# Interleaving the expert stage by half units, and one tile at a time on TensorE

### What is the reference?

```python
def moe(h, w_router, b_router, w_gate, b_gate, w_up, b_up, w_down, b_down):
    ...
    top_val, top_idx = lax.top_k(logits, TOP_K)
    weights = jax.nn.softmax(top_val, axis=-1)
    ...
    g = lax.ragged_dot(xs, w_gate, sizes) + b_gate[e_sorted]
    u = lax.ragged_dot(xs, w_up, sizes) + b_up[e_sorted]
    g = jnp.minimum(g, SWIGLU_LIMIT)
    u = jnp.clip(u, -SWIGLU_LIMIT, SWIGLU_LIMIT)
    a = (u + 1.0) * (g * jax.nn.sigmoid(SWIGLU_ALPHA * g))
    ys = lax.ragged_dot(a, w_down, sizes) + b_down[e_sorted]
    ...
    out = jnp.einsum('tk,tkd->td', weights.astype(y.dtype), y)
```

### What was edited?

ScalarE and VectorE now take leads and rests one half unit at a time, with the other work between the halves in another order; the last half unit's lead and rest (unit 5, second tile) stand behind the second sigmoid and the second gating. On TensorE a unit's first tile has its four-byte product and then its nine split products, and then the second tile the same, where before both four-byte products came first; the wait for the split activations stands behind the first four-byte product. The list of an item is copied to a buffer of its own (keep_list) ahead of take_list, and GpSimd waits for an item's output rows only ahead of the next item's.

```diff
 
+                if not (isinstance(w, int) and w == 0):
+                    pool.wait_ge(x_in, 16 * w)
+                    pool.wait_ge(x2_in, 16 * w)
                 pool.dma_start(nxt[:, :], S["list"][bass.ds(w * NT, P), :]).then_inc(list_in, 16)
                 for j in range(GR):
                     pool.dma_start(nxt2[j * NT2:(j + 1) * NT2, :], S["list"][bass.ds(w * NT + P, NT2), :]).then_inc(list2_in, 16)
...
             def body(w, first):
-                pool.wait_ge(cur_ready, w + 1)
+                pool.wait_ge(list_kept, w + 1)
                 pool.wait_ge(xt_ready, 2 * w + 2)
                 if first:
                     pool.wait_ge(x2_ready, 1)
                 fetch(w + 1)
                 pool.wait_ge(y_done, 2 * w + 2)
                 pool.wait_ge(y2_done, w + 1)
+                if not first:
+                    pool.wait_ge(y_out, 32 * w)
                 held(pool, pool_held)
                 nc.gpsimd.indirect_dma_start(out=S["r1"], out_offset=bass.IndirectOffsetOnAxis(ap=cur[:, 1:2].bitcast(U32), axis=0),
                                              in_=y_rows[:, :], in_offset=None, compute_op=ALU.add).then_inc(y_out, 16)
                 nc.gpsimd.indirect_dma_start(out=S["r1"].rearrange("n (g q) -> (n g) q", g=GR),
                                              out_offset=bass.IndirectOffsetOnAxis(ap=at2_u[:, 0:1], axis=0),
                                              in_=y_rows2[:, :], in_offset=None, compute_op=ALU.add).then_inc(y_out, 16)
-                pool.wait_ge(y_out, 32 * (w + 1))
...
         def _(act):
-            def make_leads(w, u):
-                for t in range(2):
-                    h = 2 * u + t
-                    if not (isinstance(w, int) and w == 0 and h < SLOTS):
-                        act.wait_ge(half_free, 12 * w + h - SLOTS + 1)
-                    act.wait_ge(w_in[u][t], 16 * (w + 1))
-                    if u >= 4 and t == 0:
-                        act.wait_ge(w_in[u][1], 16 * (w + 1))
-                    nc.scalar.copy(lead[h % SLOTS], raw(u, t, slice(0, SPLIT))).then_inc(lead_done, 1)
+            def make_lead(w, u, t):
+                h = 2 * u + t
+                if not (isinstance(w, int) and w == 0 and h < SLOTS):
+                    act.wait_ge(half_free, 12 * w + h - SLOTS + 1)
+                act.wait_ge(w_in[u][t], 16 * (w + 1))
+                if u >= 4 and t == 0:
+                    act.wait_ge(w_in[u][1], 16 * (w + 1))
+                nc.scalar.copy(lead[h % SLOTS], raw(u, t, slice(0, SPLIT))).then_inc(lead_done, 1)
...
             def body(w, first):
                 more = item_class(act, w)
                 before = None if first else item_class(act, w - 1)
+                if first:
+                    turned_rows(w)
+                make_lead(w, 0, 0)
                 if not first:
-                    make_leads(w, 0)
                     turned_a(w - 1, 1)
+                make_lead(w, 0, 1)
+                if first:
+                    act.wait_ge(bias_done, 3)
+                else:
                     turned_rows(w)
                     turned_a2(w - 1, before)
-                else:
-                    turned_rows(w)
-                    make_leads(w, 0)
-                    act.wait_ge(bias_done, 3)
-                make_leads(w, 1)
+                make_lead(w, 1, 0)
+                make_lead(w, 1, 1)
                 if not first:
                     weighted_rows(w - 1, before)
                 with act.If(more < 1):
@@ -1572,12 +1578,15 @@
                     act.wait_ge(x2_ready, w + 1)
                     nc.scalar.copy(x2f[:, :, :], psb[6][:, 0:KC * NT2].rearrange("p (k n) -> p k n", n=NT2)).then_inc(x2f_done, 1)
...
                 held(act, act_held)
-                make_leads(w, 2)
-                make_leads(w, 3)
+                make_lead(w, 2, 0)
+                make_lead(w, 2, 1)
+                make_lead(w, 3, 0)
                 sigmoid(w, first, 0)
-                make_leads(w, 4)
+                make_lead(w, 3, 1)
+                make_lead(w, 4, 0)
                 turned_a(w, 0)
-                make_leads(w, 5)
+                make_lead(w, 4, 1)
+                make_lead(w, 5, 0)
                 sigmoid(w, first, 1)
                 with act.If(more < 1):
                     act.sem_inc(s2_done, 1)
@@ -1586,6 +1595,7 @@
                     act.wait_ge(a_done, 2 * w + 2)
                     nc.scalar.activation(s_sb[0:2 * NT2, :], g_sb[0:2 * NT2, :], ACT.Sigmoid, scale=1.702).then_inc(s2_done, 1)
                 held(act, act_held)
+                make_lead(w, 5, 1)
...
-            def make_rests(w, u):
-                for t in range(2):
-                    h = 2 * u + t
-                    dve.wait_ge(lead_done, 12 * w + h + 1)
-                    v.tensor_tensor(rest[h % SLOTS], raw(u, t, slice(0, SPLIT)), lead[h % SLOTS].bitcast(F32), ALU.subtract).then_inc(rest_done, 1)
+            def make_rest(w, u, t):
+                h = 2 * u + t
+                dve.wait_ge(lead_done, 12 * w + h + 1)
+                v.tensor_tensor(rest[h % SLOTS], raw(u, t, slice(0, SPLIT)), lead[h % SLOTS].bitcast(F32), ALU.subtract).then_inc(rest_done, 1)
...
-            def take_list(w, first):
+            def keep_list(w, first):
+
                 dve.wait_ge(list_in, 16 * (w + 1))
                 dve.wait_ge(list2_in, 16 * GR * (w + 1))
+                if not first:
+                    dve.wait_ge(cur_ready, w)
+                v.tensor_copy(kept[:, :].bitcast(U32), nxt[:, :].bitcast(U32))
+                v.tensor_copy(kept2[:, :].bitcast(U32), nxt2[:, :].bitcast(U32)).then_inc(list_kept, 1)
+
+            def take_list(w, first):
                 if not first:
                     dve.wait_ge(y_out, 32 * w)
                     dve.wait_ge(y_done, 2 * w)
                     dve.wait_ge(y2_done, w)
-                v.tensor_copy(cur[:, :].bitcast(U32), nxt[:, :].bitcast(U32))
-                v.tensor_copy(at2[:, :], nxt2[:, 1:2].bitcast(U32)).then_inc(at_step, 1)
+                dve.wait_ge(list_kept, w + 1)
+                v.tensor_copy(cur[:, :].bitcast(U32), kept[:, :].bitcast(U32))
+                v.tensor_copy(at2[:, :], kept2[:, 1:2].bitcast(U32)).then_inc(at_step, 1)
                 dve.wait_ge(at_step, 2 * w + 1)
                 v.scalar_tensor_tensor(at2[:, :], at2[:, :], float(GR), row_e[:, 2:3], ALU.mult, ALU.add).then_inc(at_step, 1)
                 dve.wait_ge(at_step, 2 * w + 2)
                 v.tensor_copy(at2_u[:, :], at2[:, :])
-                v.tensor_copy(cur2[:, :].bitcast(U32), nxt2[:, :].bitcast(U32)).then_inc(cur_ready, 1)
+                v.tensor_copy(cur2[:, :].bitcast(U32), kept2[:, :].bitcast(U32)).then_inc(cur_ready, 1)
...
             def body(w, first):
                 more = item_class(dve, w)
+                if first:
+                    rest_rows(w)
+                make_rest(w, 0, 0)
                 if not first:
-                    make_rests(w, 0)
                     rest_a(w - 1, 1)
-                    rest_rows(w)
+                make_rest(w, 0, 1)
+                if first:
+                    for k in range(TOP):
+                        dve.wait_ge(list_out[k], 16 * TT)
                 else:
                     rest_rows(w)
-                    make_rests(w, 0)
-                    for k in range(TOP):
-                        dve.wait_ge(list_out[k], 16 * TT)
-                make_rests(w, 1)
-                make_rests(w, 2)
+                make_rest(w, 1, 0)
+                keep_list(w, first)
+                make_rest(w, 1, 1)
+                make_rest(w, 2, 0)
                 selectors(w, first)
-                make_rests(w, 3)
+                make_rest(w, 2, 1)
+                make_rest(w, 3, 0)
+                gated(w, first, 0)
+                make_rest(w, 3, 1)
+                make_rest(w, 4, 0)
                 take_list(w, first)
-                gated(w, first, 0)
-                make_rests(w, 4)
                 rest_a(w, 0)
-                make_rests(w, 5)
+                make_rest(w, 4, 1)
+                make_rest(w, 5, 0)
                 gated(w, first, 1)
                 gated_more(w, more)
+                make_rest(w, 5, 1)
...
-            def unit(w, u, whole, l, r_, first_k, to, before=False):
+            def unit(w, u, whole, l, r_, first_k, to, split_done, n, before=False):
 
 
                 for t in range(2):
                     pe.wait_ge(w_in[u][t], 16 * (w + 1))
                 for t in range(2):
+                    h = 2 * u + t
                     last = mm(to[t], whole, raw(u, t, slice(SPLIT, KH)).rearrange("p k n -> p (k n)"), start=first_k, stop=False)
                     if before and t == 0:
                         last.then_inc(unit_free, 1)
-                for t in range(2):
-                    h = 2 * u + t
+                    if t == 0:
+                        pe.wait_ge(split_done, n)
```

(18 more changed lines are left out.)

### What did one profiled run look like?

The page is one execution under the profiler, slowest core; times in us unless marked ns, Lnnn a source line. Parts: engine busy times, 40 slices in busy tenths (PEclk is TensorE's granted clock), DMA queues, the critical chain, the costliest instruction groups (busy, mean ns, idle before and its releaser), DMA issues. The chain is left out here.

```text
span 3048.7 us, 37760 instructions
## 1 busy us (share of the span) xinstructions
PE 2725.3 (89%) x12424; PEld 1760.4 (58%) x12425; DVE 1917.2 (63%) x3197; ACT 1156.0 (38%) x1501; POOL 483.0 (16%) x503
## 2 busy tenths in 40 slices
PE   1887999999999996698999999999999999999968
PEld 1464544444476475365665666666666666666656
DVE  3753589999578656365665656555665656666636
ACT  3201431111234211354554545445554545555522
POOL 0000025110000200411121211112111111211210
PEclk9958999999999897899999999999999999999989
DMA  3353001011100533778796969778787777988742
GB/s 95 49 76 95 28 28 49 28 55 63 56 1 1 162 112 107 224 277 290 264 332 234 353 227 341 251 273 301 283 305 272 270 245 273 330 303 288 244 147 90
DMA packets 277366, 565.60 MB, mean 186 GB/s; under 512 B 48963, under 2 KB 64837, under 8 KB 277285
## 3 DMA queue, kind: packets, MB, share of 16 engines
q1 hardware_dynamic: 239908, 515.50, 48.2%
q0 software_dynamic: 23760, 41.54, 5.9%
q10 hardware_dynamic: 13616, 7.50, 1.1%
HBM read 518.51 MB, written 52.12 MB: 187 GB/s over the span
## 5 line engine op out<-in xcount | busy, mean ns | idle before, releaser
L1508 ACT CAST d_leads<-ring 128x1536 fp32r<-128x1536 f32 x272 | 400.8, 1479 | 510.3 <-PE banks L1838 510.3
L1631 DVE TENSOR_TENSOR rest_y<-ring,d_leads 128x1536 fp32r<-128x1536 f32 x136 | 239.1, 1759 | 286.6 <-ACT d_leads L1508 286.6
L1836 PE MATMUL banks<-d_leads,d_xl 128*128 128x512 f32 x816 | 376.4, 461 | 0.0
L1631 DVE TENSOR_TENSOR d_rests<-ring,d_leads 128x1536 fp32r<-128x1536 f32 x136 | 236.0, 1757 | 202.9 <-ACT d_leads L1508 202.9
L1837 PE MATMUL banks<-d_leads,d_xr 128*128 128x512 f32 x816 | 318.9, 391 | 0.0
L1508 ACT CAST d_leads<-d_w_d 128x1536 fp32r<-128x1536 f32 x136 | 201.2, 1480 | 193.0 <-PE banks L1838 193.0
L1829 PE MATMUL banks<-ring,d_xf 128*128 128x512 f32 x544 | 264.4, 609 | 2.6 <-issue 2.6
L1829 PE MATMUL banks<-d_w_d,d_af 128*128 128x512 f32 x272 | 152.7, 690 | 98.0 <-issue 98.0
L923 PE MATMUL banks<-hT,b_wring 128*128 128x512 f32 x512 | 222.3, 592 | 0.0
L1836 PE MATMUL banks<-d_leads,d_al 128*128 128x512 f32 x408 | 202.5, 496 | 0.0
L1837 PEld LDWEIGHTS banks<-d_leads,d_xr 128*128 128x128 f32 x816 | 154.1, 189 | 61.9 <-issue 33.1
(11 more groups left out here) (412 smaller groups left out, 4805.3 us busy)
## 6 DMA issues: line engine op xcount, KB each, us to landing
ring<-w_gate SPq DMA_DIRECT2D x136, 1024.0 KB, 7.5
ring<-w_up SPq DMA_DIRECT2D x136, 1024.0 KB, 10.0
d_w_d<-w_down SPq DMA_DIRECT2D x136, 1024.0 KB, 7.2
b_wring<-w_in SPq DMA_DIRECT2D x7, 2048.0 KB, 7.7
a_x_all<-x SPq DMA_DIRECT2D x8, 512.0 KB, 11.5
s_mix_s<-b_buf SPq DMA_DIRECT2D x16, 256.0 KB, 2.0
s_gate_a<-b_buf SPq DMA_DIRECT2D x16, 256.0 KB, 2.0
c_gate<-s_gate_a SPq DMA_DIRECT2D x16, 256.0 KB, 2.8
```

The source lines that it names most:

```text
L1508: nc.scalar.copy(lead[h % SLOTS], raw(u, t, slice(0, SPLIT))).then_inc(lead_done, 1)
L1631: v.tensor_tensor(rest[h % SLOTS], raw(u, t, slice(0, SPLIT)), lead[h % SLOTS].bitcast(F32), ALU.subtract).then_inc(rest_done, 1)
L1836: mm(to[t], l[:, k, :], lead[h % SLOTS][:, k, :], start=False, stop=False)
```

### How fast was the old version?

| | before |
|---|---|
| time, median of 3 runs | 3046.3 us (3046.05 to 3054.22) |
| time of the profiled execution | 3050.7 us |
| span of the profiled execution | 3048.7 us |
| TensorE busy over the span | 2725.3 us (89%) |
| TensorE busy from 1600 to 1800 us | 188.1 of 200 us, mean granted clock 0.97 |
| VectorE and ScalarE busy in the same stretch | 118.8 and 99.9 us |
| idle time of TensorE ahead of the down matrix's four-byte products (line 1829) from 1350 to 2950 us | 97.5 us, 34 times, 3.1 us at most |
| distance between the starts of consecutive split products | 0.23 us |

### Faster or slower?

Run time went down by 4.0%.

| | before | after |
|---|---|---|
| median | 3046.18 us (3038.59 to 3054.22, 4 runs) | 2924.28 us (2922.48 to 2926.71, 4 runs) |
| profiled span | 3048.7 us | 2922.3 us |
| expert stage, 33 item intervals | 1578.4 us | 1456.9 us |
| of it, TensorE without work | 99.6 us | 9.5 us |
| of it, TensorE busy | 1478.7 us | 1447.4 us |

The ratio is 0.960, with a 95% interval of 0.9574 to 0.9626: faster by 122 us. An item interval runs from the start of one item's last bias product (line 1916 before, 1941 after) to the same start in the next item. The intervals hold 121.5 us of the 126.4 us between the two spans. Idle time is an interval's length less TensorE's busy time, which is the first number behind the length. An item is narrow when it has at most 128 tokens, and wide when it has up to 32 more. An interval of some 156 products is that of a narrow item, one of some 312 that of a wide one.

The account below looks back on a forecast made before the run. The prediction took TensorE to bound the expert stage and summed 3046 - 70 (idle time won ahead of unit 5) + 43 (extra changes between product kinds) = 3019, say 3020 us, range 2985 to 3050.

Parts of the forecast that it names:

- What bounds the kernel, and where the change acts: Expert stage: TensorE is the bound, busy 188 of 200 us; nearly all the rest is one wait per item before unit 5.
- Idle time won, 70 us: Ahead of unit 5: 1.3 us gained in wide items, 2.5 us in others, about 2.1 on average, 70 us for 33 items.
- No term for the clock: The forecast sum held only idle time won (70 us) and the price of kind changes (43 us), nothing for TensorE's clock.
- Price of a change between four-byte and split products, 0.21 us for a pair and 43 us in all: On TensorE, each unit changes kind twice instead of once; one more pair costs about 0.21 us, 43 us for 204 units.
- The way to a slower time (3077 us): VectorE reaches the activations' rest hardly earlier, winning 30 us, while switches cost 61 us: 3077 us; chance of slower 0.14.
- The list kept apart and the later wait for output rows: The kept list and GpSimd's later wait for output rows were claimed to be off TensorE's path; no size was given.

### Why the time fell by 122 us and not by 27

The main cause of the measured outcome is that TensorE no longer waits 2.8 to 3.1 us ahead of each item's last unit, and that its clock no longer falls behind that wait. The wait was for the rest of the second half of the activations, which VectorE made only behind two subtractions of weights. Most of the gain comes from the order of ScalarE and VectorE: with their new order and GpSimd's alone the kernel took 2959.1 us, against 3048.2. Idle time in the expert stage fell from 99.6 to 9.5 us, 90 us; the full clock gave back some 37 us, as measured with useless products in place of the wait; the extra changes between four-byte and split products took about 10 us. That makes 117 us of the 121.5 us in the stage. The rest is not accounted for one by one.

An item is narrow with at most 128 tokens and wide with more, and an interval runs from the end of one item to the end of the next.

- **What bounds the kernel, and where the change acts: right.** The prediction took TensorE as the bound, and the wait ahead of each item's last unit as nearly its only idle time. It was: of 99.6 us without work in the stage 95.2 us stood there. With one place of the change alone, the copy and the rest of the activations between the two half units of the next item's first unit, the kernel took 2954.9 against 3048.3 us.
- **Idle time won, 70 us: mechanism right, too small.** The prediction took 2.5 us in narrow and 1.3 us in wide items. Measured are 3.0 us (3.02 to 0) and 2.2 us (2.83 to 0.59), and 90 us in all. The lead and rest of the last half unit, which the change puts late, cost less than was set against the gain: in a narrow item of the kernel after both are done before TensorE turns the activations, and ScalarE then waits 1.83 us for TensorE.
- **No term for the clock: the step that failed most.** The prediction added up idle time and the price of changes, with each item at one speed. In the kernel before 21 of 33 intervals had a granted clock of 0.92 to 0.97, and it fell to 0.50, the 1.2 GHz level, for products right behind the wait. With useless products in the place of the wait the clock stayed at 1.00 in 32 of 33 intervals and the time fell by 38 us (3048.2 to 3010.4), with the last unit starting no earlier. The mean clock of 0.97 over 200 us was in the table of the kernel before, and the sum makes no use of it. The Trainium skill, page "TensorE: Matmul & The Clock Gate", section "What's actually happening", says that a gate sets the array's clock by how busy it has been recently. By that rule filling the gap restores the clock, and these runs agree.
- **Price of a change between four-byte and split products, 0.21 us for a pair and 43 us in all: mechanism real, four times too large.** With only TensorE's order of kinds put back, narrow items were 0.27 us shorter, 0.05 us for a unit, and the stage's busy time 10 us less. The prediction read steps of 0.34 and 0.33 us, for 0.23, in a wide item, beside products that use 32 columns of the array. In a narrow item of the kernel before the step from the last bias product into the four-byte product is 0.23 us (1533.55 to 1533.78), like any other. So the step into a four-byte run at full width cost nothing there, and the 0.33 us goes with the shapes of 32 columns; the step out of one was not read apart.
- **The way to a slower time (3077 us): did not come.** It needed VectorE to reach the activations' rest hardly earlier, and a price of 0.3 us for a pair of changes. VectorE was in time in narrow items, and in wide ones late by 0.59 us.
- **The list kept apart and the later wait for output rows: taken as off the path; nothing contradicts it.** The kernel with the single place moved has neither, and is as fast as the one with the whole part of the three other engines (2954.9 and 2959.1 us). The two differ in other places of the order as well, so this does not show it for the two alone.

TensorE's new order by tiles is by itself a gain over the kernel before (3001.8 us with it alone), since it starts four-byte work while the activations' rest is made. Beside the new order of the other engines its interleaving costs: with both four-byte products first and the wait behind them the kernel took 2906.6 against 2924.3 us. What helps is the wait placed behind the four-byte work, not the alternation: with the other engines' new order and both four-byte products first, moving the wait from ahead of the two to behind them took the time from 2959.1 to 2906.6 us.

### What carries over to other kernels?

A wait of a few microseconds once in each pass can be paid twice on TensorE, as here: look at the granted clock just behind the wait, and price the wait with the slow products that follow it. Where several engines hand a small result on in turn, put it between the pieces of their bulk work, and put the wait for it behind all work that can go without it. Take the price of a change of order from a place that has the same shapes on both sides.

### What did the hardware show beyond that?

- An idle stretch of 2.8 to 3.1 us was enough to halve TensorE's clock afterwards. It was low in 21 of 33 intervals, two of which had a further stretch of 2.26 or 2.14 us. That cost 1.6 us or 2.9 us each in narrow items (41.47, 43.11 and 44.35 us with the same work). Eleven intervals with the same wait stayed at 1.00, so the length of the wait alone does not settle it; what does was not tried.
- Shorter waits mostly left the clock alone. In each variant the second interval was low, and it had a further stretch of 2.96 to 3.68 us at its start; the third of the single-place run had one of 3.82 us and was low too. Of the rest, waits of 1.36 or 1.16 us (one place moved) lowered the clock in none of 31 intervals, 1.65 us (the other engines' part alone) in 3 of 11, and two stretches of 0.80 and 1.09 us, or 0.60 and 1.09 (TensorE's part alone), in 5 of 32. Here too the length alone does not settle it.
- Products of no use, added to the engine that bounds the kernel, made it 38 us faster (3048.2 to 3010.4 us).
